# Which gate/up tiles of an expert get landing places, and the order in which SyncE asks for weights

## The chip, the cores and the metric

One core of one Trainium2 chip. The metric is the device time of one execution in microseconds (us); lower is better. Engines are named as in the profile: PE is TensorE (matmuls), PEld its weight loads, DVE VectorE, ACT ScalarE, POOL GpSimd, SP SyncE. SPq is SP's instruction stream, in which it issues DMAs and waits for semaphores. The granted clock of PE (PEclk) is a share of 2.4 GHz; its other level is 1.2 GHz (0.5).

## What is computed

One step of a decoder layer for 256 prompt tokens and 8 sample tokens: projections, block-sparse attention over a paged cache, memory attention, a short convolution, an output projection, and then a mixture of experts, which is what matters here:

```python
logits = xt @ w_router + b_router          # 264 tokens, 32 experts, top 4
def expert_block(xb, e):                   # a block of tokens of expert e
    gu = xb @ w_gate_up[e] + b_gate_up[e]  # 1024 x 2048, float32
    g, u = split(gu); g = min(g, 7); u = clip(u, -7, 7)
    return ((u + 1) * g * sigmoid(1.702 * g)) @ w_down[e] + b_down[e]   # 1024 x 1024
```

All 32 experts are used, so 8 MB of gate/up weights and 4 MB of down weights of each are read from HBM once: 384 MB in all.

## The kernel before

The weights of an expert are cut into pieces of 1 MB, 128 partitions of 8 KB each: eight gate/up tiles (k = 0 to 7, each 128 of the 1024 input rows) and four down tiles. There is one home for each: `gate_up_w[:, k, :]` and `down_tiles[:, k, :]`, used by every expert in turn. Three further places of 1 MB, `staged`, are landing places (the profile calls them pages_a, since they lie in a buffer that held cache pages before): a gate/up tile of the next expert can be fetched into one while the current expert still needs the home, and POOL copies it home (L1521) when the home is free.

The tokens of an expert come in blocks of up to 32. The number of blocks depends on the routing; this input makes 51 blocks, numbered 0 to 50, of 32 experts, numbered 0 to 31. PE begins each block with a bias matmul (L934, four instructions), so the starts of the L934 groups number the blocks, and where SP's wait for the last block of an expert ends tells how many blocks the expert has: expert 5 has four (8 to 11), expert 6 three (12 to 14), expert 7 one (15), expert 16 three (25 to 27), expert 23 three (37 to 39); ten others have two, and eighteen, expert 7 among them, have one.

PE's order in block i is fixed: bias; gate/up tiles 0, 1, 2 (L943, 8 matmuls each); the turned hidden rows of block i-1 (L969); tile 3; the down matmuls of block i-1 (L992, four down tiles of 8 matmuls); tile 4; in every second block the gather of the next token rows (L915, L919, L927) around tile 5; in every fourth block a sum over tokens (L1004) behind tile 5; tiles 6 and 7. Then DVE and ACT make the hidden rows of block i (L1952 to L1959). So the down tiles of an expert are free only after tile 3 of the first block of the next expert, and the down matmuls of the expert's own blocks but the last stand inside its next block.

`gu_used` and `dn_used` count tiles that PE has finished, `gu_in[k]` and `dn_in[k]` tiles that are at home, `stage_in` tiles that have landed in a landing place. SP issues all weight DMAs in one stream, in program order: a wait holds back everything behind it. For expert e it asked for
- S(e): tiles 0 to 2 into the landing places (L530), each as soon as the same tile of expert e-1 is at home,
- H(e): tiles 3 to 7 into their homes (L519), each as soon as the last block of expert e-1 has used tile k,
- D(e): the four down tiles (L523), each as soon as the last block of expert e-1 has used it.

POOL copies tile k home when it has landed and the last block of expert e-1 has used tile k. For expert 1 all eight tiles go home directly. After the last expert come the final down matmuls, the sums over tokens and a layer norm.

Of the kernel before, what the change touches and what calls it, by code (L numbers as in the profile page):

```python
# [32 lines left out]
PARTS = 128  # L33
# [14 lines left out]
def layer_kernel(nc, x_prompt, x_sample, cache_k, cache_v, cache_mem_k, cache_mem_v, state_conv, page_table,  # L48
# [8 lines left out]
    KC = D // PARTS  # L57
# [12 lines left out]
    E = w_router.shape[2]  # L70
# [5 lines left out]
    MAX_BLOCKS = E + (T * TOPK) // (SLOTS + 1)  # L76
# [3 lines left out]
    QUARTER = D // 4  # L80
    DK = FF // (2 * PARTS)
    STAGED = 3
    QSCALE = HD ** -0.5
    ALPHA = 2.0 ** 0.25
    EPS = 1e-5
# [11 lines left out]
    with ctx:  # L97
        def sb(name, shape, dt=F32):
            return ctx.enter_context(nc.sbuf_tensor(name, shape, dt))

        def sem(name):
            return ctx.enter_context(nc.semaphore(name))
# [3 lines left out]
        gate_up_w = sb("gate_up_w", [PARTS, KC, 2 * FF])  # L106
# [16 lines left out]
        last_block = block_table[:, ENTRIES:ENTRIES + E]  # L123
# [66 lines left out]
        ln2_gain, ln2_bias = RA[:, 6 * D:7 * D], RA[:, 7 * D:8 * D]  # L190
        staged = RA[:, 0:STAGED * 2 * FF].rearrange("p (k n) -> p k n", k=STAGED)
        assert STAGED * 2 * FF <= 6 * D
        rb = {"n": 0}
# [183 lines left out]
        gu_in = [sem(f"gate_up_in{k}") for k in range(KC)]  # L377
        stage_in, STAGE_IN = (w_q_in, w_k_in, w_v_in)[0:STAGED], 16
        dn_in = [sem(f"down_in{k}") for k in range(DK)]
# [67 lines left out]
        def _(sp):  # L447
# [33 lines left out]
            gu_k = w_gate_up[0].rearrange("e (k p) n -> e p k n", p=PARTS)  # L481
# [29 lines left out]
            load_gate_up(0, 1)  # L511
            sp.wait_ge(table_ready, 1)

            def load_expert(e, first):

                last = sp.value_load(last_block[0:1, bass.ds(e - 1, 1)], min_val=0, max_val=MAX_BLOCKS - 1)
                for k in range(first, KC):
                    sp.wait_ge(gu_used, last * KC + (k + 1))
                    sp.dma_start(gate_up_w[:, k, :],  # L519
                                 gu_k[bass.ds(e, 1), :, k, :].rearrange("a p n -> (a p) n")).then_inc(gu_in[k], 16)  # L520
                for k in range(DK):
                    sp.wait_ge(dn_used, last * DK + (k + 1))
                    sp.dma_start(down_tiles[:, k, :],  # L523
                                 dn_k[bass.ds(e, 1), :, k, :].rearrange("a p n -> (a p) n")).then_inc(dn_in[k], 16)

            load_expert(1, 0)
            with sp.Fori(2, E) as e:
                for k in range(STAGED):
                    sp.wait_ge(gu_in[k], e * 16)
                    sp.dma_start(staged[:, k, :],  # L530
                                 gu_k[bass.ds(e, 1), :, k, :].rearrange("a p n -> (a p) n")).then_inc(stage_in[k], 16)
                load_expert(e, STAGED)

            last_no = sp.value_load(n_blocks[0:1, 1:2], min_val=E - 1, max_val=MAX_BLOCKS - 1)
            sp.wait_ge(gu_used, last_no * KC + 4)
# [563 lines left out]
        def _(act):  # L1099
# [5 lines left out]
            for i, (kind, n) in enumerate(tiles):  # L1105
# [8 lines left out]
                elif kind == "proj":  # L1114
                    dst, src = p_cols[:, n, :], src[:, 0:T]
                    if n < CK or CM <= n < CB:
                        scale = QSCALE
                elif kind == "mt":
# [227 lines left out]
        def _(pool):  # L1346
# [83 lines left out]
            for h in range(HEADS):  # L1430
                last = pool.tensor_scalar(head_slope_eye[:, h, :], ident, -2.0 ** (-8.0 * (h + 1) / HEADS), None, ALU.mult)
# [83 lines left out]

            with pool.Fori(2, E) as e:
                last = pool.value_load(last_block[0:1, bass.ds(e - 1, 1)], min_val=0, max_val=MAX_BLOCKS - 1)
                for k in range(STAGED):
                    pool.wait_ge(stage_in[k], e * 16 + (STAGE_IN - 16))
                    pool.wait_ge(gu_used, last * KC + (k + 1))  # L1520
                    pool.tensor_copy(gate_up_w[:, k, :], staged[:, k, :]).then_inc(gu_in[k], 16)  # L1521

            pool.wait_ge(ln2_in, 32)
            pool.wait_ge(final_centered, 1)
# [566 lines left out]
```

## Time and profile before

| | |
|---|---|
| median of 3 runs | 1324.04 us (1320.74 to 1330.34) |
| the profiled execution | 1330.0 us, of which the span of its instructions 1328.3 us |
| mean granted clock of PE | 0.872 |
| PE busy, POOL busy | 1026.0 us (77%), 326.0 us (25%) |
| DMA | 499.13 MB, mean 376 GB/s |

The weight stream of the experts begins at about 319 us and its last piece lands shortly after 1300 us. Busy times are of the whole span; whether an engine or the DMA sets the pace is read stretch by stretch.

### The profile page before, as it was taken

How to read it: one execution, taken by the hardware profiler on the slowest of the kernel's cores; microseconds unless marked ns; L12 is line 12 of the kernel's file. 1: busy time of each engine (PE TensorE's matmuls, PEld its weight loads, DVE VectorE, ACT ScalarE, POOL GpSimd, SP SyncE). 2: the span in 40 equal slices, each digit the busy share in tenths (PEclk: the TensorE clock that was granted, in tenths of full speed). 3: DMA queues.
4: the chain of work that ended last, by engine and by line, in shares of the span. 5: the costliest groups of instructions: out<-in, count | busy, mean ns of one | idle time of the engine just before them, and what ended most of it. 6: DMA issues, size and time to landing. Idle time of an engine off the chain costs nothing.

```text
span 1328.3 us, 20414 instructions
## 1 busy us (share of the span) xinstructions
PE 1026.0 (77%) x7278; PEld 399.1 (30%) x7279; DVE 558.8 (42%) x952; ACT 229.0 (17%) x504; POOL 326.0 (25%) x228
## 2 busy tenths in 40 slices
PE   7997678986995899855466559966779975958956
PEld 5775343433331233211012113221212321222313
DVE  1699775438441445521112114522415451234414
ACT  1212352222211111200000101100111110101112
POOL 2576731204611110112221111111112102221110
PEclk9999588987997999977777769977989997889979
DMA  9986889898999949699999999899999989999992
GB/s 362 398 316 248 340 331 330 356 370 338 396 422 422 422 185 363 274 422 421 422 422 422 422 422 422 324 411 422 421 422 422 386 343 423 421 422 422 422 422 100
DMA packets 72404, 499.13 MB, mean 376 GB/s; under 512 B 7357, under 2 KB 7930, under 8 KB 19034
## 3 DMA queue, kind: packets, MB, share of 16 engines
q1 hardware_dynamic: 66336, 429.88, 79.1%
q0 software_dynamic: 4688, 67.26, 12.7%
q10 hardware_dynamic: 1354, 1.65, 0.3%
q8 instruction: 16, 0.26, 0.1%
q14 instruction: 10, 0.08, 0.0%
HBM read 496.06 MB, written 2.71 MB: 375 GB/s over the span
## 4 chain that ended last, share of the span: by engine, by line
DMA 41%; PE 36%; DVE 8%; POOL 6%; issue 5%; SPq 3%; ACT 1%; POOLq 0%; ACTq 0%; DVEq 0%
DMA pages_a<-in_w_gate_up 28%; PE bank L943 12%; PE bank L992 10%; DMA down_w<-in_w_down 7%; POOL gate_up_w L1521 3%; DMA gate_up_w<-in_w_gate_up 2%; DVE down_w L1583 2%; PE bank L727 2%; PE bank L816 2%; SPq L530 1%; PE bank L1004 1%; DMA pages_b<-in_cache_k,page_row 1%; PE bank L969 1%; PE bank L599 1%; DMA pages_b<-in_cache_v,page_row 1%
## 5 line engine op out<-in xcount | busy, mean ns | idle before, releaser
L943 PE MATMUL bank<-gate_up_w,pages_b 128*32 128x512 f32 x3264 | 446.5, 655 | 214.5 <-POOL gate_up_w L1521 208.4
L1521 POOL COPY gate_up_w<-pages_a 128x2048 f32<-128x2048 f32 x90 | 171.4, 1910 | 763.4 <-DMA pages_a<-in_w_gate_up 632.2
L1927 DVE TENSOR_TENSOR pages_b<-bank,work 32x512 f32<-32x512 f32 x100 | 68.4, 684 | 471.2 <-ACT work L1290 469.5
L943 PEld LDWEIGHTS bank<-gate_up_w,pages_b 128*32 128x32 f32 x3264 | 90.1, 114 | 456.2 <-POOL gate_up_w L1521 283.1
L992 PE MATMUL bank<-down_w,pages_b 128*32 128x512 f32 x1632 | 188.3, 594 | 12.2 <-DMA down_w<-in_w_down 12.2
L1290 ACT ACTIVATE work<-bank 32x512 f32<-32x512 f32 x100 | 58.8, 588 | 225.5 <-PE bank L992 224.3
L992 PEld LDWEIGHTS bank<-down_w,pages_b 128*32 128x32 f32 x1632 | 50.7, 110 | 145.6 <-issue 115.1
L1284 ACT ACTIVATE pages_b<-bank 128x256 f32<-128x256 f32 x51 | 19.5, 383 | 376.5 <-PE bank L969 376.5
L1952 DVE TENSOR_SCALAR pages_b<-bank 128x256 f32<-128x256 f32 x51 | 21.6, 424 | 143.4 <-PE bank L943 143.4
L599 PE MATMUL bank<-x_cols,gate_up_w 128*128 128x264 f32 x256 | 61.0, 400 | 0.6 <-ACT x_cols L1128 0.6
L599 PEld LDWEIGHTS bank<-x_cols,gate_up_w 128*128 128x128 f32 x256 | 49.9, 197 | 13.1 <-issue 2.3
L1295 ACT ACTIVATE pages_b<-pages_b 128x256 f32<-128x256 f32 x51 | 21.2, 417 | 177.7 <-DVE pages_b L1952 177.7
L1583 DVE TENSOR_REDUCE down_w<-pages_b 128x32 f32<-128x2048 f32 x20 | 45.3, 2280 | 2.4 <-POOL pages_b L1420 2.2
L1004 PE MATMUL bank<-pages_b 128*128 128x264 f32 x192 | 45.9, 393 | 0.0
L1420 POOL TENSOR_TENSOR pages_b<-pages_b,gate_up_w 128x2048 f32<-128x2048 f32 x8 | 36.1, 4527 | 33.7 <-ACT gate_up_w L1134 25.1
L1577 DVE TENSOR_TENSOR pages_b<-pages_b,bank 128x2048 f32<-128x2048 f32 x12 | 27.4, 2279 | 38.9 <-ACT gate_up_w L1134 25.9
L1935 DVE TENSOR_TENSOR pages_b<-pages_b,bank 128x264 f32<-128x264 f32 x96 | 41.2, 430 | 4.9 <-PE bank L1004 3.6
L1004 PEld LDWEIGHTS bank<-pages_b 128*128 128x128 f32 x192 | 35.3, 189 | 15.7 <-issue 10.1
L727 PE MATMUL bank<-gate_up_w,x_cols 128*128 128x512 f32 x64 | 31.0, 640 | 3.5 <-DVE x_cols L1773 3.5
L915 PE MATMUL bank<-x_cols,pages_b 128*64 128x512 bf16 x200 | 31.5, 395 | 2.3 <-POOLq L1512 2.3
L969 PEld LDWEIGHTS bank<-consts,pages_b 128*128 128x128 f32 x102 | 16.1, 206 | 55.1 <-issue 28.7
L1956 DVE SCALAR_TENSOR_TENSOR pages_b<-pages_b 128x256 f32<-128x256 f32 x51 | 29.2, 573 | 5.7
(370 smaller groups left out, 1060.8 us busy)
## 6 DMA issues: line engine op xcount, KB each, us to landing
gate_up_w<-in_w_gate_up SPq DMA_DIRECT2D x166, 1024.0 KB, 15.3
down_w<-in_w_down SPq DMA_DIRECT2D x128, 1024.0 KB, 10.8
pages_a<-in_w_gate_up SPq DMA_DIRECT2D x90, 1024.0 KB, 16.3
gate_up_w<-in_w_in SPq DMA_DIRECT2D x4, 2048.0 KB, 18.8
gate_up_w<-in_w_out SPq DMA_DIRECT2D x1, 4096.0 KB, 18.3
pages_a<-in_w_in SPq DMA_DIRECT2D x1, 2048.0 KB, 25.8
pages_a<-in_w_mem_kv SPq DMA_DIRECT2D x1, 2048.0 KB, 27.7
down_w<-in_cache_mem_v SPq DMA_DIRECT2D x1, 2048.0 KB, 16.7
```

The source lines that it names most:

```text
L599: last = pe.matmul(out[:, 0:T], w, x_cols[:, k, :], start=(k == 0), stop=(k == KC - 1))
L727: last = pe.matmul(banks[half][0:rows, :], o_cols[:, j, c * PARTS:c * PARTS + rows], w_o[:, j, half * HALF:(half + 1) * HALF], start=(j == ...
L915: pe.matmul(p_gather[half * PAIR:(half + 1) * PAIR, :], slot_hot_b[:, c, :], x_pieces[c][piece][:, half * HALF:(half + 1) * HALF], start=( ...
L943: last = pe.matmul(p_gu[side][g * SLOTS:(g + 1) * SLOTS, :], xg_t[:, k % 4, k // 4, side * SLOTS:(side + 1) * SLOTS], gate_up_w[:, k, :].r ...
L992: last = pe.matmul(p_down[at_row:at_row + SLOTS, :], hid_t[:, r, k, :], down_rows[:, k, r, h * HALF:(h + 1) * HALF], start=(k == 0), stop= ...
L1004: pe.matmul(bank[5 + u % 3][:, 0:T], quad_rows[:, u * PARTS:(u + 1) * PARTS], slot_weight_t, start=True, stop=True).then_inc(sum_ready, 1)
L1290: act.activation(down_part[h * PAIR:h * PAIR + SLOTS, :], bank[1][h * PAIR + SLOTS:(h + 1) * PAIR, :], ACT.Copy)\
L1420: pool.tensor_tensor(pages, pages, q_wide[b % 4].unsqueeze(1).broadcast_to([PARTS, 4, AW]), ALU.mult)\
L1521: pool.tensor_copy(gate_up_w[:, k, :], staged[:, k, :]).then_inc(gu_in[k], 16)
L1583: last = dve.tensor_reduce(scores[:, 4 * q:4 * q + 4, b * HEADS:(b + 1) * HEADS], page_quarter(b, q).rearrange("p (g h d) -> p g h d", g=4 ...
L1927: dve.tensor_tensor(quad_rows[block * SLOTS:(block + 1) * SLOTS, h * HALF:(h + 1) * HALF], bank[1][h * PAIR:h * PAIR + SLOTS, :], down_par ...
L1935: dve.tensor_tensor(expert_sum[:, u, :], expert_sum[:, u, :], bank[5 + u % 3][:, 0:T], ALU.add)\
```

## The change

The landing places serve tiles 5, 6 and 7 in place of 0, 1 and 2, and tiles 0 to 4 go home directly. And SP's order is another: with the letters of above, before it was

S(e), H(e), D(e), S(e+1), H(e+1), D(e+1), ...

and now it is, for e = 1 to 30,

S(e+1), D(e), H(e+1), S(e+2), D(e+1), H(e+2), ..., and D(31) at the end.

Each DMA waits for the same kind of event as before, for its own tile. The number of DMAs, their size and the number of POOL copies are the same. Two values are loaded into registers for each expert in place of one. The core of the diff:

```diff
+    HOMED = KC - STAGED
...
-            def load_expert(e, first):
-                last = sp.value_load(last_block[0:1, bass.ds(e - 1, 1)], min_val=0, max_val=MAX_BLOCKS - 1)
-                for k in range(first, KC):
+            def load_next_homed(e, tiles_k):
+                last = last_of(e)
+                for k in tiles_k:
                     sp.wait_ge(gu_used, last * KC + (k + 1))
                     sp.dma_start(gate_up_w[:, k, :],
-                                 gu_k[bass.ds(e, 1), ...]).then_inc(gu_in[k], 16)
+                                 gu_next[bass.ds(e, 1), ...]).then_inc(gu_in[k], 16)
+            def load_next_staged(e):
+                for k in range(HOMED, KC):
+                    sp.wait_ge(gu_in[k], e * 16 + 16)
+                    sp.dma_start(staged[:, k - HOMED, :], gu_next[bass.ds(e, 1), ...]).then_inc(stage_in[k - HOMED], 16)
+            def load_downs(e):
+                last = last_of(e - 1)
                 for k in range(DK):
                     sp.wait_ge(dn_used, last * DK + (k + 1))
                     sp.dma_start(down_tiles[:, k, :], dn_k[bass.ds(e, 1), ...]).then_inc(dn_in[k], 16)
-            load_expert(1, 0)
-            with sp.Fori(2, E) as e:
-                for k in range(STAGED):
-                    sp.wait_ge(gu_in[k], e * 16)
-                    sp.dma_start(staged[:, k, :], gu_k[bass.ds(e, 1), ...]).then_inc(stage_in[k], 16)
-                load_expert(e, STAGED)
+            load_next_homed(0, range(KC))
+            with sp.Fori(1, E - 1) as e:
+                load_next_staged(e)
+                load_downs(e)
+                load_next_homed(e, range(HOMED))
+            load_downs(E - 1)
...
-                for k in range(STAGED):
-                    pool.wait_ge(stage_in[k], e * 16 + (STAGE_IN - 16))
+                for k in range(HOMED, KC):
+                    pool.wait_ge(stage_in[k - HOMED], e * 16 + (STAGE_IN - 16))
                     pool.wait_ge(gu_used, last * KC + (k + 1))
-                    pool.tensor_copy(gate_up_w[:, k, :], staged[:, k, :]).then_inc(gu_in[k], 16)
+                    pool.tensor_copy(gate_up_w[:, k, :], staged[:, k - HOMED, :]).then_inc(gu_in[k], 16)
```

## Rows read from the trace of the kernel before

**Rows 1.** The page, part 2: what the DMA moved in forty slices of 33.2 us

```profile
GB/s 362 398 316 248 340 331 330 356 370 338 396 422 422 422 185 363 274 422 421 422 422 422 422 422 422 324 411 422 421 422 422 386 343 423 421 422 422 422 422 100
```

**Rows 2.** Stretches of the span: length, busy per engine, PEclk, DMA share, GB/s

```profile
340.00:366.00 26.00, 23.73 (x204) 7.44 (x196) 10.12 (x22) 4.82 (x10) 12.71 (x8) 0.93 0.96 386
366.00:476.00 110.00, 91.15 (x752) 29.79 (x748) 39.94 (x85) 16.20 (x35) 17.04 (x9) 0.94 1.01 422
476.00:512.00 36.00, 35.33 (x321) 11.29 (x317) 21.22 (x35) 8.23 (x18) 5.76 (x3) 1.00 0.42 155
550.00:838.00 288.00, 182.32 (x1336) 51.85 (x1336) 68.14 (x151) 30.51 (x65) 51.12 (x27) 0.77 1.01 422
838.00:870.00 32.00, 31.32 (x266) 11.29 (x258) 20.58 (x35) 5.50 (x12) 5.76 (x3) 1.00 0.80 308
1056.00:1088.00 32.00, 31.33 (x266) 11.43 (x262) 20.70 (x34) 5.90 (x13) 5.76 (x3) 1.00 0.78 301
```

**Rows 3.** DMA issues, 497.5 to 502 us: one tile alone, us to landing

```profile
gate_up_w<-in_w_gate_up SPq DMA_DIRECT2D x1, 1024.0 KB, 4.8
```

**Rows 4.** Timeline of SP: start, us, count of issues

```profile
540.83 7.19 SPq L519 DMA_DIRECT2D gate_up_w<-in_w_gate_up  x5
...
823.37 1.49 SPq L530 DMA_DIRECT2D pages_a<-in_w_gate_up  x3
845.63 9.69 SPq L519 DMA_DIRECT2D gate_up_w<-in_w_gate_up  x5
```

**Rows 5.** Timeline of PE, blocks 26 and 27, of expert 16

```profile
835.96 1.07 PE L992 MATMUL bank<-down_w,pages_b 128*32 128x512 f32 x8 [1.02 <-DMA down_w<-in_w_down]
836.84 3.62 PE L943 MATMUL bank<-gate_up_w,pages_b 128*32 128x512 f32 x32
840.28 0.40 PE L934 MATMUL bank<-work,small 96*32 96x512 bf16 x4
840.50 2.76 PE L943 MATMUL bank<-gate_up_w,pages_b 128*32 128x512 f32 x24
...
844.36 1.07 PE L943 MATMUL bank<-gate_up_w,pages_b 128*32 128x512 f32 x8
845.24 3.62 PE L992 MATMUL bank<-down_w,pages_b 128*32 128x512 f32 x32
848.68 1.04 PE L943 MATMUL bank<-gate_up_w,pages_b 128*32 128x512 f32 x8
...
851.28 1.07 PE L943 MATMUL bank<-gate_up_w,pages_b 128*32 128x512 f32 x8
```

**Rows 6.** The chain in order of time: down tile 3 of expert 5

```profile
460.54 14.08 DMA down_w<-in_w_down
```

**Rows 7.** Timeline of PE, start of block 14, the last of expert 6

```profile
535.69 2.76 PE L943 MATMUL bank<-gate_up_w,pages_b 128*32 128x512 f32 x24
```

**Rows 8.** Timeline of POOL: copies of expert 17's tiles

```profile
841.70 5.76 POOL L1521 COPY gate_up_w<-pages_a 128x2048 f32<-128x2048 f32 x3 [26.06 <-PE bank L943]
```

**Rows 9.** Timeline of PE, block 50, the last, and the end

```profile
1284.75 1.06 PE L943 MATMUL bank<-gate_up_w,pages_b 128*32 128x512 f32 x8
1285.64 3.62 PE L992 MATMUL bank<-down_w,pages_b 128*32 128x512 f32 x32
1289.07 2.76 PE L943 MATMUL bank<-gate_up_w,pages_b 128*32 128x512 f32 x24
1292.94 1.07 PE L943 MATMUL bank<-gate_up_w,pages_b 128*32 128x512 f32 x8 [1.11 <-DMA gate_up_w<-in_w_gate_up]
...
1303.76 4.02 PE L992 MATMUL bank<-down_w,pages_b 128*32 128x512 f32 x32
```

**Rows 10.** Timeline of PE, block 18, the only one of expert 10

```profile
631.75 1.94 PE L943 MATMUL bank<-gate_up_w,pages_b 128*32 128x512 f32 x8 [12.14 <-POOL gate_up_w L1521]
...
639.03 3.62 PE L992 MATMUL bank<-down_w,pages_b 128*32 128x512 f32 x32
...
647.05 1.06 PE L943 MATMUL bank<-gate_up_w,pages_b 128*32 128x512 f32 x8 [1.42 <-DMA gate_up_w<-in_w_gate_up]
```

More of the change, by code:

```diff
@@ L512, in _, with last_of @@
             sp.wait_ge(table_ready, 1)
-            def load_expert(e, first):
-                last = sp.value_load(last_block[0:1, bass.ds(e - 1, 1)], min_val=0, max_val=MAX_BLOCKS - 1)
-                for k in range(first, KC):
+            def last_of(e):
+                return sp.value_load(last_block[0:1, bass.ds(e, 1)], min_val=0, max_val=MAX_BLOCKS - 1)
+            gu_next = w_gate_up[0, 1:E].rearrange("e (k p) n -> e p k n", p=PARTS)
+            def load_next_homed(e, tiles_k):
+                last = last_of(e)
+                for k in tiles_k:
                     sp.wait_ge(gu_used, last * KC + (k + 1))
                     sp.dma_start(gate_up_w[:, k, :],
-                                 gu_k[bass.ds(e, 1), :, k, :].rearrange("a p n -> (a p) n")).then_inc(gu_in[k], 16)
+                                 gu_next[bass.ds(e, 1), :, k, :].rearrange("a p n -> (a p) n")).then_inc(gu_in[k], 16)
+            def load_next_staged(e):
+                for k in range(HOMED, KC):
+                    sp.wait_ge(gu_in[k], e * 16 + 16)
+                    sp.dma_start(staged[:, k - HOMED, :],
+                                 gu_next[bass.ds(e, 1), :, k, :].rearrange("a p n -> (a p) n")).then_inc(stage_in[k - HOMED], 16)
+            def load_downs(e):
+                last = last_of(e - 1)
                 for k in range(DK):
@@ L524, in load_expert @@
                                  dn_k[bass.ds(e, 1), :, k, :].rearrange("a p n -> (a p) n")).then_inc(dn_in[k], 16)
-            load_expert(1, 0)
-            with sp.Fori(2, E) as e:
-                for k in range(STAGED):
-                    sp.wait_ge(gu_in[k], e * 16)
-                    sp.dma_start(staged[:, k, :],
-                                 gu_k[bass.ds(e, 1), :, k, :].rearrange("a p n -> (a p) n")).then_inc(stage_in[k], 16)
-                load_expert(e, STAGED)
+            load_next_homed(0, range(KC))
[4 more added lines that the diff above has]
+            load_downs(E - 1)
             last_no = sp.value_load(n_blocks[0:1, 1:2], min_val=E - 1, max_val=MAX_BLOCKS - 1)
```

## The prediction

> **What bounds the kernel now.** I read the slices of the page first [rows 1]: from the twelfth on the DMA moves 422 GB/s in most of them, and there is no higher figure that lasts. In the stretches of the table [rows 2] the same state reads as a DMA share of 1.01. There PE waits for weights: it is busy 182 us of 288 between 550 and 838 us. So the time is the bytes at 422 GB/s (2.49 us for a tile of 1.049 MB) plus the time in which the stream stands still, plus the tail behind its last gate/up tile. An edit that moves no byte can only change the last two.
>
> With a share of 1.01 as full, the stream stands still for 26 x (1 - 0.96/1.01) = 1.3 us in 340 to 366, 36 x (1 - 0.42/1.01) = 21.0 us in 476 to 512, 6.7 us in 838 to 870 and 7.3 us in 1056 to 1088 [rows 2]. The slices show one more hole, about 10 us around 535 [rows 1]. All but the first lie where an expert has three or four blocks: all that may be prefetched is there, and SP waits for the last block to free a home. PE is then busy without a break (35.3 us of 36, granted clock 1.00).
>
> How such a hole is made is seen at expert 16. In block 26, its second, PE waited for down tile D(16)3 until 835.96 [rows 5]; PE then did tiles 4 to 7, block 27 began, and once its tile 3 was used SP issued H(17) at 845.63 [rows 4], 9.67 us after the landing. A tile issued into an empty queue lands after 4.8 us [rows 3], 2.3 more than its transfer. Behind D(16)3 three landing tiles were queued (823.37), 7.46 us of work. Hole: 9.67 + 2.3 - 7.46 = 4.5 us. Then SP had only tile 3 free: tile 4 starts 848.68 - 844.36 = 4.32 us after it, since the down matmuls lie between, and one transfer covers 2.49 of that: another 1.8 us. Sum 6.3 us, against 6.7 and 7.3 from the stretches, so the reckoning holds.
>
> **The change part by part.**
>
> Bytes, DMAs and copies: as many as before, so nothing. The second register load is made before SP's wait, so the wait hides it; uncovered it would be well under 1 us an expert.
>
> Restart of the stream. H(e+1) now begins with tile 0, not 3. In block 27 tile 0 starts at 840.50, tile 3 at 844.36 [rows 5]: 3.86 us sooner, and three more homes follow at PE's pace, so the 1.8 us between tiles 3 and 4 goes too. A gain of 5.7 us a hole, as far as this goes.
>
> Place of D(e) in the stream. S(e+1) now stands ahead of D(e): D(e) lands three tiles, 7.46 us, later in the stream. An expert of two blocks or more needs it in its second block, and there PE already waits for it (the 1.02 us at 835.96 [rows 5]; the chain runs through D(5)3 too, 460.54 + 14.08 = 474.62 [rows 6]). And behind D(e) there is now nothing queued but H(e+1), which needs PE. For expert 16: from the landing of D(16)3 to the start of tile 0 of block 27 is 840.50 - 835.96 = 4.54 us, from a tile's start to SP's issue 845.63 - 844.36 = 1.27 us, so 5.8 us; with the 2.3 us the hole is 8.1 us. Next in the order is S(18), which waits for the copy of tile 5 of expert 17. That tile starts at 851.28 [rows 5], so it is used about 852.4; a copy takes 5.76/3 = 1.92 us [rows 8], so S(18) goes out about 854.5. The five home tiles, begun with an issue at 841.77, last 12.4 us, until 854.2: 0.3 us more. So 8.4 us against 6.3 by the same reckoning (+2.1), or against the measured 6.7 and 7.3 (+1.4 in the mean). I take +1.8 each for experts 16 and 23: +3.6 us. Bounds 0.5 and 2.5 each.
>
> The Trainium skill, DMA: Bandwidth & Descriptors (Anatomy of one DMA), gives about 2.0 us fixed plus bytes at 436 GB/s for another issuing path; that would make 4.4 of the 4.8 us and each hole 0.4 us shorter, in both kernels. The row is used.
>
> Experts 5 and 6. From 475 to 557 us PE is the bound; what counts is when the stream starts again in the last block of expert 6 and from where, and in both kernels it starts with five home tiles to go. PE comes later by the later landing of D(5)3: 7.46 less the 1.3 us of early holes, which go because S(2) and D(1) now stand ahead of H(2); so 6.2 us (5.2 if I read the hole from the 386 GB/s [rows 2]). H(7) goes out at 535.69 [rows 7] + 1.27 + 6.2 = 543.2 us; before it was 540.83 [rows 4] plus the 1.8 us lost after its first tile, 542.6. +0.6 us, between -0.4 and +2.5 (D(6) would come 8.0 us later against PE's 6.2, if PE should meet it).
>
> Everywhere else the question is whether SP stands at a wait until the queue is dry. One block an expert: D(e) waits for the first down matmuls, 0.89 + 1.27 = 2.2 us after tile 3 starts [rows 9], while tile 4 and S(e+1) (9.9 us) are on the way; less the 2.3 us, 5.4 us to spare. Two blocks: once D(e)3 is there, tile 5 starts 3.4 us later (from the fourth down tile, 845.24 + 3 x 0.87 = 847.84, to 851.28 [rows 5]) and is copied 3.1 us after that; five home tiles cover 12.4 us: 12.4 - 2.3 - 6.5 = 3.6 us to spare. So nothing. Down spacing (0.86 us) is far below a transfer.
>
> The tail. The fifth piece from the end of the stream was tile 7 of expert 31 (used at 1292.94 [rows 9]); now it is tile 4. Call its landing L. Tile 3 starts at L - 2.49; the down matmuls of block 49 follow 0.89 us later and last 3.43 us (1285.64 to 1289.07 [rows 9]), so tile 4 starts at L + 1.83 and tile 7, three tiles of 0.87 on, at L + 4.5. Before, tile 7 started at L. From there the end follows in both: DVE, then the last down matmuls 10.8 us later (1303.76). D(31) waits for block 49's down matmuls and so leaves 2 us of hole, but its last tile lands at L + 11.9, needed from L + 15.3 on. +4.5 us.
>
> Sum: 3.6 + 0.6 + 4.5 = +8.7 us on the 1330.0 us of the profiled execution (span 1328.3), 0.65%; on the median of the runs 1324.04 that is **1332.6 us**, say 1332. About 1% (13 us) is what a measurement here can tell from no change, so I forecast "same", on the slow side.
>
> **The rivals.**
>
> *Faster: the earlier restart counts in full.* If PE's pace in the multi-block experts isn't held by D(e), the three holes that matter (experts 6, 16, 23) lose 5.7 us each: -17.1 + 4.5 = -12.6, 1311 us. It needs D(e) to be early in the second block. Against it: PE waits for it now, and it moves back by 7.46 us. 8 in 100.
>
> *Slower: PE at half clock while tiles trickle in.* After its idle time PE runs at half clock (tile 0 of block 18 took 1.94 us, not 1.06) and was back at full clock when the down matmuls came, 3.62 us long [rows 10]. Now tiles 0 to 4 arrive 2.49 us apart, with idle time between, ahead of the down matmuls. Should the clock stay at 1.2 GHz there, tile 3, down and tiles 4 to 7 double: the tail grows by 0.9 + 3.4 + 2.6 = 6.9 us. In experts 5, 16 and 23 PE then ends tile 3 at 9.2 us after tile 0 landed (3 x 2.49 + 1.7), down at 16.1, tiles 4 to 7 at 23.1, with a gather at about 28; the second block's tiles 0 to 3 take 4 us, so its fourth down tile is due at 30 to 35 us, against D(e)3 at 11 x 2.49 = 27.4 us: some 5 us late, three times. 1324 + 8.7 + 6.9 + 15 = 1355 us; with half of it 1343. It decides by the clock when tile 3 is used. Against it: at 647.05 a tile came after 1.42 us of idle time and took 1.06 us, full clock. 12 in 100. [...]
>
> *Slower: SP stuck at the copies.* If the copies come over 3.6 us later than reckoned, each of the ten two-block experts makes a hole; 5 us late gives 14 us, 1347 us. Copies have been steady at 1.9 us. 3 in 100.
>
> **How the numbers follow.** Forecast 77 in 100, rivals 8, 12 and 3. With all lower bounds the sum is 1.0 - 0.4 + 4.5 = +5, with the upper ones +12; the medians of three runs stray by some 4 us. The forecast's own range is thus 1322 to 1341. To leave out no more than 2 in 10 it is stretched part of the way to both neighbours, 1318 to 1344. Slower by over 1% (above 1337.3): the two slow rivals, 0.15. Faster by over 1% (below 1310.8): over half of the first, 0.05. Within: 0.80.
>
> **What would show it.** Stretches: no hole at 340 to 366; one hole of some 8 us in each of experts 16 and 23, longer than before and in one piece, begun when the last down tile lands. PE's waits for down_w in second blocks longer, by several us in all; SP's for L943 restarted at tile 0. In the last block down between tiles 3 and 4, and tile 7 some 4.5 us after tile 4 landed. Wrong if holes at 16 and 23 shrink, if L992 runs at 6.9 us behind tile 3, or if small holes recur with every expert.

## The result and the profile after

The changed kernel takes 1338.11 us (median of 4 runs, 1337.04 to 1346.72) against 1323.12 us (1320.74 to 1330.34): ratio 1.0118, 95% interval 1.0061 to 1.0176. It is slower, by about 15 us where 8.7 were forecast: clear of the scatter, inside the range (1318 to 1344), and just over the 1% that I had taken as the bound of "no change". The profiled execution took 1338.15 us, span 1336.4.

The page after, part 2, and three groups of part 5 (out<-in, shapes, count | busy, mean ns | idle time before them and what ended it):

```profile
GB/s 363 393 315 254 368 348 291 394 366 339 417 419 416 412 118 368 309 421 422 421 422 421 422 422 422 277 424 422 422 421 423 331 382 422 422 403 422 421 384 100
...
L1538 POOL COPY gate_up_w<-pages_a 128x2048 f32<-128x2048 f32 x90 | 173.3, 1956 | 763.3 <-PE bank L960 763.3
...
L1976 DVE TENSOR_TENSOR pages_b<-pages_b 128x256 f32<-128x256 f32 x51 | 70.5, 1383 | 1.7
...
L986 PE MATMUL bank<-consts,pages_b 128*128 128x128 f32 x102 | 27.2, 352 | 12.5 <-DVE pages_b L1976 12.5
```

The last group in the kernel before, where it is L969:

```profile
L969 PE MATMUL bank<-consts,pages_b 128*128 128x128 f32 x102 | 27.7, 357 | 2.7 <-DVE pages_b L1959 2.7
```

The full rate is the same 422 GB/s as in [rows 1]. The slices are low at the same long experts: slice 15 has 118 where it had 185, slice 26 has 277 where it had 324, and the pairs 16 and 17, 32 and 33 come to about what they did. A small dip is new, slice 36 with 403. The copies no longer wait for a landing but for PE, always. L1976 is DVE's product of the hidden rows (L1959 before, where its median was 0.425 us): here its mean is 1.38 us, since 30 of the 51 begin during a copy and take 1.99 us; before, only 4 did. PE's idle time before L986, where it waits for that product, is 12.5 us against 2.7. That I had not seen coming.

The stretches that answer to [rows 2] (length, busy of PE, PEld, DVE, ACT, POOL, PEclk, DMA share, GB/s):

```profile
340.00:366.00 26.00, 21.39 (x176) 6.44 (x172) 10.48 (x18) 4.23 (x9) 9.37 (x6) 0.93 1.01 417
...
472.00:512.00 40.00, 40.00 (x362) 12.72 (x358) 15.67 (x34) 8.50 (x19) 3.14 (x2) 1.00 0.41 168
526.00:550.00 24.00, 24.00 (x219) 7.56 (x215) 8.38 (x21) 5.20 (x11) 0.00 (x0) 1.00 0.52 212
838.00:870.00 32.00, 30.98 (x280) 9.71 (x276) 17.06 (x33) 6.28 (x14) 5.76 (x3) 1.00 0.69 270
1056.00:1088.00 32.00, 30.80 (x280) 9.60 (x276) 17.33 (x33) 6.28 (x14) 5.76 (x3) 1.00 0.72 283
...
1170.00:1182.00 12.00, 10.98 (x102) 3.51 (x98) 5.96 (x10) 1.85 (x6) 5.76 (x3) 1.00 0.96 365
```

Two more of the kernel before:

```profile
530.00:550.00 20.00, 19.33 (x180) 6.04 (x172) 13.84 (x22) 4.61 (x10) 6.49 (x3) 1.00 0.46 172
862.00:868.00 6.00, 6.00 (x43) 3.48 (x36) 4.42 (x10) 1.18 (x2) 0.00 (x0) 1.00 0.95 320
```

Read as before (length x (1 - share/1.01)), the stream stands still for 0.0, 23.8, 11.6, 10.1 and 9.2 us; before it was 1.3, 21.0, 10.9 (530 to 550, share 0.46), 6.7 and 7.3. With 0.6 us of a new small hole at 1170 to 1182 that is 8.1 us more. The tail is 4.1 us longer (below). The weight stream began at 315.77 us here and at 319.04 before; counted from there to the end of the span the change costs 1020.6 - 1009.3 = 11.4 us in the two profiled executions. (Their front parts, which the change doesn't touch, differ by the other 3.3 us.)

This reading has a weakness. The share counts the time that packets take, and it stays near full where the rate does not: in 862 to 868 of the kernel before it is 0.95 at only 320 GB/s. So the share hides part of a hole in which pieces trickle in, and the kernel before has more of those. Counting pieces is safer. Both kernels fetch the same 384 pieces of 1 MB, 12 for each expert, so the landing of the n-th piece can be compared, with time counted from 315.77 and 319.04. By that count the changed kernel falls behind by 0.5 us up to the 25th piece (experts 0 and 1), gains 1.5 at the early hole, and loses 3.8 at experts 5 and 6, 2.2 at expert 16, 1.0 at expert 23 and 1.3 at the new small hole around 1173. At the fifth piece from the end (landed at 1296.85, before 1292.89) it is 7.2 us behind. With the tail's 4.1 that is the 11.4 us.

At expert 16, the timeline of SP and that of PE (start, us, count, [idle before <- what ended it]):

```profile
829.37 2.90 SPq L541 DMA_DIRECT2D down_w<-in_w_down  x4
850.04 7.77 SPq L526 DMA_DIRECT2D gate_up_w<-in_w_gate_up  x5
862.16 4.17 SPq L533 DMA_DIRECT2D pages_a<-in_w_gate_up  x3
```

```profile
810.67 1.06 PE L1009 MATMUL bank<-down_w,pages_b 128*32 128x512 f32 x8 [1.02 <-DMA down_w<-in_w_down]
813.16 1.65 PE L1009 MATMUL bank<-down_w,pages_b 128*32 128x512 f32 x8 [1.43 <-DMA down_w<-in_w_down]
814.57 3.07 PE L960 MATMUL bank<-gate_up_w,pages_b 128*32 128x512 f32 x16
...
826.81 0.50 PE L986 MATMUL bank<-consts,pages_b 128*128 128x128 f32 x2 [0.76 <-DVE pages_b L1976]
...
841.71 3.62 PE L1009 MATMUL bank<-down_w,pages_b 128*32 128x512 f32 x32
845.14 3.62 PE L960 MATMUL bank<-gate_up_w,pages_b 128*32 128x512 f32 x32
848.58 0.40 PE L951 MATMUL bank<-work,small 96*32 96x512 bf16 x4
848.80 2.76 PE L960 MATMUL bank<-gate_up_w,pages_b 128*32 128x512 f32 x24
```

SP restarts H(17) 1.24 us after tile 0 of block 27 starts (1.27 were used). But PE met D(16) without a wait at 841.71: D(16)3 landed at 842.93 and was used from 844.3 on. The chain runs not through it but through D(15)3 and from there through PE:

```profile
797.97 15.15 DMA down_w<-in_w_down
```

PE was late itself. It had lost time twice since D(15)3 landed at 813.12. That down tile took 1.65 us and the two gate/up tiles behind it 3.07, where the same work took 1.07 and 1.90 us before: behind waits of 1.02 and 1.43 us for single down tiles its clock was at 1.2 GHz for a moment (granted clock of 800 to 820: 0.91), 1.8 us in all. And at 826.81 it waited 0.76 us for DVE's slow product. So H(17) goes out 7.1 us after D(16)3 landed, not the 5.8 of the forecast.

The small hole at 1173 also begins with single down tiles and the half clock, at an expert of two blocks. PE, in the expert's last block:

```profile
1156.49 1.07 PE L1009 MATMUL bank<-down_w,pages_b 128*32 128x512 f32 x8
1158.98 1.07 PE L1009 MATMUL bank<-down_w,pages_b 128*32 128x512 f32 x8 [1.42 <-DMA down_w<-in_w_down]
1161.46 1.79 PE L1009 MATMUL bank<-down_w,pages_b 128*32 128x512 f32 x8 [1.42 <-DMA down_w<-in_w_down]
1163.95 1.94 PE L1009 MATMUL bank<-down_w,pages_b 128*32 128x512 f32 x8 [0.69 <-DMA down_w<-in_w_down]
1165.65 1.93 PE L960 MATMUL bank<-gate_up_w,pages_b 128*32 128x512 f32 x8
```

The granted clock of 1158 to 1174 is 0.79. Tile 5 starts at 1169.61, 5.7 us behind the fourth down tile where 3.4 were reckoned, and its copy lets S(e+2) go out at 1172.92.

The tail, from the timeline of PE, against [rows 9]:

```profile
1294.46 1.07 PE L960 MATMUL bank<-gate_up_w,pages_b 128*32 128x512 f32 x8 [0.98 <-DMA gate_up_w<-in_w_gate_up]
1295.34 3.62 PE L1009 MATMUL bank<-down_w,pages_b 128*32 128x512 f32 x32
1298.78 3.62 PE L960 MATMUL bank<-gate_up_w,pages_b 128*32 128x512 f32 x32
```

Tile 3 starts as it lands, tile 4 would land 2.49 us on, at L = 1296.95. Down stands between them; tile 7, the last of the four at 1298.78, starts at 1301.4, L + 4.45. From L to the end are 39.5 us, before 35.4 (1292.94 to 1328.3).

### The profile page after: what moved, and what is told of

It reads as the page before. It is cut to its first block, busy times and chain, and to the rows that moved or that the text cites. A ratio compares the mean times of both kernels' runs of the same rounds, so it can differ in the third digit from the quotient of the medians.

```text
span 1336.4 us, 20537 instructions
## 1 busy us (share of the span) xinstructions
PE 1031.2 (77%) x7278; PEld 401.2 (30%) x7279; DVE 588.4 (44%) x952; ACT 228.8 (17%) x504; POOL 327.8 (25%) x228
## 3 DMA queue, kind: packets, MB, share of 16 engines
q10 hardware_dynamic: 1354, 1.65, 0.3%
## 4 chain that ended last, share of the span: by engine, by line
PE 40%; DMA 39%; DVE 10%; issue 4%; POOL 3%; SPq 3%; ACT 1%; ACTq 0%; DVEq 0%; POOLq 0%
DMA gate_up_w<-in_w_gate_up 27%; PE bank L960 13%; PE bank L1009 11%; DMA down_w<-in_w_down 9%; DVE down_w L1600 2%; PE bank L744 2%; PE bank L1021 2%; DVE pages_b L1976 2%; PE bank L833 2%; PE bank L932 1%; SPq L526 1%; PE bank L616 1%; DMA pages_b<-in_cache_v,page_row 1%; PE bank L986 1%; POOL pages_b L1526 1%
## 5 line engine op out<-in xcount | busy, mean ns | idle before, releaser
L1009 PE MATMUL bank<-down_w,pages_b 128*32 128x512 f32 x1632 | 196.8, 613 | 26.3 <-DMA down_w<-in_w_down 26.2
L1976 DVE TENSOR_TENSOR pages_b<-pages_b 128x256 f32<-128x256 f32 x51 | 70.5, 1383 | 1.7
L1973 DVE SCALAR_TENSOR_TENSOR pages_b<-pages_b 128x256 f32<-128x256 f32 x51 | 34.8, 682 | 5.7
L986 PE MATMUL bank<-consts,pages_b 128*128 128x128 f32 x102 | 27.2, 352 | 12.5 <-DVE pages_b L1976 12.5
L986 PEld LDWEIGHTS bank<-consts,pages_b 128*128 128x128 f32 x102 | 16.1, 206 | 63.1 <-DVE pages_b L1976 41.1
```

Source lines behind the costliest of these rows:

```text
L986: last = pe.transpose(p_hid_t[:, r * PARTS:(r + 1) * PARTS], hid.rearrange("p (c r) -> p r c", r=2)[:, r, :], ident[:, :])
L1009: last = pe.matmul(p_down[at_row:at_row + SLOTS, :], hid_t[:, r, k, :], down_rows[:, k, r, h * HALF:(h + 1) * HALF], start=(k == 0), stop= ...
L1976: dve.tensor_tensor(hid, up_v, sig_v, ALU.mult).then_inc(hd_ready, 1)
```

## Experiments

All ratios are to the kernel before, in the same job.

**Order alone, tiles alone.** The change has two halves; each was undone.

```diff
 # order only: landing places for tiles 0 to 2, as before
-                for k in range(HOMED, KC):     # S(e+1), and POOL's copies
+                for k in range(STAGED):
...
-                load_next_homed(e, range(HOMED))
+                load_next_homed(e, range(STAGED, KC))
```

> The changed kernel with tiles 0 to 2 in the landing places again; only the new order S(e+1), D(e), H(e+1) is kept. Theory (D(e) late in the stream sets PE, and PE sets when H(e+1) may start): the holes at experts 16 and 23 are 9.67 + 2.3 = 12.0 us plus 1.8 us behind the first tile, about 14 us each against 9 to 10 in the changed kernel, and each two-block expert adds a hole of some 2 us between tiles 3 and 4, since down tile 3 and the release of home tile 4 lie one behind the other with only one transfer between. In all some 35 to 40 us over the kernel before, ratio 1.03. Rival (the order is harmless, the loss comes from the new tiles' copies): ratio 1.00, with holes as before. No expectation that it beats the kernel before.

Measured: 1385.55 us, ratio 1.0435 (1.0382 to 1.0488). Stretches, and PE's waits (us in total, times, longest):

```profile
864.00:886.00 22.00, 19.47 (x176) 6.10 (x180) 12.00 (x14) 4.13 (x8) 5.76 (x3) 1.00 0.42 148
970.00:978.00 8.00, 7.45 (x58) 2.02 (x54) 1.37 (x2) 2.16 (x4) 0.00 (x0) 0.80 0.67 253
```

```profile
PE bank L1009 <- DMA down_w<-in_w_down: 61.2, 51, 4.5
```

The hole at expert 16 is 12.9 us in this stretch (14 were expected); between tiles 3 and 4 at a two-block expert 2.7 us stand still; PE waits for down tiles 61.2 us, 26.2 in the changed kernel. The theory had the kinds and places right and the sum somewhat low (3% against 4.4%).

```diff
 # tiles only: the order of before
+                load_downs(e)
                 load_next_staged(e)
-                load_downs(e)
                 load_next_homed(e, range(HOMED))
```

> The changed kernel with the order of before, D(e) ahead of S(e+1); only the landing tiles 5 to 7 are kept. Theory: D(e) can be asked for only after tile 3 and the first down matmuls of the block whose tile 4 is the last thing in the queue, so the stream runs dry for some 2 us with every expert (about 55 to 60 us in all, ratio 1.04 to 1.045), while the single holes at experts 16 and 23 shrink to about 4 us, because D(e) lands three tiles earlier. Rival (prefetching the last tiles is a gain by itself and the order costs): ratio 0.99, no small holes.

Measured: 1396.96 us, ratio 1.0515 (1.0469 to 1.0560).

```profile
600.00:610.00 10.00, 10.00 (x72) 3.23 (x65) 1.98 (x4) 1.56 (x3) 0.00 (x0) 0.84 0.78 304
628.00:640.00 12.00, 9.55 (x74) 2.37 (x72) 0.45 (x1) 1.42 (x3) 0.00 (x0) 0.90 0.85 344
...
878.00:890.00 12.00, 12.00 (x118) 3.73 (x114) 5.99 (x11) 1.98 (x4) 0.00 (x0) 1.00 0.77 304
```

The small hole is there with every expert (2.3 and 1.9 us here), and that at expert 16's restart falls to 2.9 us, as D(e) comes three tiles earlier. The time is above what was expected (ratio 1.04 to 1.045). So either half alone costs about four times what both cost together: the new order is what the new tiles need, since S(e+1) is the only work that SP can ask for while D(e) waits for the down matmuls.

**When the copies run.**

```diff
+                pool.wait_ge(hd_ready, last + 1)
                 for k in range(HOMED, KC):
                     pool.wait_ge(stage_in[k - HOMED], e * 16 + (STAGE_IN - 16))
```

> The changed kernel, but POOL copies the three landed tiles only when the hidden rows of the block before are made, so that no copy runs beside DVE's last step on them. Theory (the copies slow DVE's product, 0.42 to 2.0 us, and PE waits for it in the stretches where PE is the bound): that product takes 0.42 us again, PE's waits for it go from 12.5 us to near 0, and the holes before experts 7, 17 and 24 start to end 1 to 2 us sooner each; but the landing places come free 4 us later, which makes the small hole at S(e+2) in those three places 3 to 4 us, and some at two-block experts. Sum between -2 and +10 us against the changed kernel's 1338. Rival (DVE's product is slow for another reason): it stays at 2.0 us.

Measured: 1382.47 us, ratio 1.0408 (1.0370 to 1.0446). DVE's product is back at a median of 0.425 us, none of it beside a copy, and PE's waits for it are gone, so POOL's copies are what slows it. The price was far beyond what I expected: +44 us by the medians (38 by the two ratios) against -2 to +10. A two-block expert, from the stretches and SP's waits:

```profile
976.00:990.00 14.00, 14.00 (x118) 5.91 (x108) 10.48 (x19) 2.25 (x5) 6.00 (x3) 1.00 0.64 242
```

```profile
SPq L533 <- POOL gate_up_w L1539: 260.2, 87, 9.5
```

Here 5.1 us stand still where the changed kernel has nothing. SP waited up to 9.5 us for a copy with everything else behind it. The copies started 3.8 to 7.7 us (median 4.6) after tile 5 was used, against 0.16 in the changed kernel. This is the third rival's mechanism brought about on purpose: I had put 3.6 us to spare at two-block experts, and such a delay goes through it at once. I should have applied that figure to my own experiment. By the count of pieces about 29 us of the loss lie at the two-block experts, some 3 us each, and 15 at experts 5, 6, 16 and 23.

**The product with one operand in PSUM.**

```diff
+        sig_v = bank[3][:, 2 * PARTS:4 * PARTS]
         final = ((bank[6], bank[7]), (bank[0], bank[4]), (bank[2], bank[3]))
```

> The changed kernel with the sigmoid rows in PSUM (free columns of the bank that holds the turned hidden rows), so that DVE's product reads one operand from SBUF and one from PSUM; nothing else differs. Theory (two SBUF operands of DVE collide with POOL's copy): the product takes about 0.45 us even while a copy runs, PE's waits for it go from 12.5 us to under 4, and the time falls by 2 to 5 us from 1338, since only the waits in the stretches where PE is the bound count (2.8 us in 476 to 560, 1.8 us each in 800 to 870 and 1020 to 1090). Rival (these waits are hidden by the weight stream): same time within 1 us, though the waits go.

Measured: 1335.96 us, ratio 1.0077 (1.0049 to 1.0106). Groups by line:

```profile
L1977 DVE TENSOR_TENSOR pages_b<-pages_b,bank 128x256 f32<-128x256 f32 x51 | 21.5, 421 | 1.7
...
L987 PE MATMUL bank<-consts,pages_b 128*128 128x128 f32 x102 | 27.1, 350 | 0.4 <-DVE pages_b L1977 0.4
```

The product takes 0.42 us with the copies where they were, and PE's waits for it are gone (12.5 us to 0.4). The time falls by 2 us in the medians and 0.4% in the ratios, whose intervals overlap, so this pair alone doesn't show a gain; the next pairs test it again.

**One landing tile behind D(e) instead of ahead.**

```diff
-                load_next_staged(e)
+                load_next_staged(e, range(HOMED, KC - 1))
                 load_downs(e)
+                load_next_staged(e, range(KC - 1, KC))
```

> The changed kernel, but D(e) is asked for ahead of the third landing tile: tiles 5 and 6 of e+1, D(e), tile 7 of e+1, H(e+1). Theory (each tile that stands ahead of D(e) makes the holes of the long experts 2.49 us longer, as D(e) sets PE): the holes at experts 16 and 23 fall from 9.5 and 8.4 us to about 7, and the time by 2 to 5 us against the changed kernel (ratio to the kernel before about 1.009 instead of 1.012). There are two transfers and tile 4 left to cover the wait for the down matmuls, 7.5 - 2.2 - 2.3 = 3 us to spare, so no small holes. Rival (D's place is indifferent): holes and time as in the changed kernel. Rival (the cover is too thin): a hole of about 1 us with every expert, ratio 1.03.

Measured: 1333.06 us, ratio 1.0069 (1.0044 to 1.0095). The stretch 838 to 876 in this kernel, and the same of the changed one:

```profile
838.00:876.00 38.00, 36.25 (x310) 12.72 (x306) 19.27 (x38) 6.64 (x14) 9.13 (x5) 1.00 0.81 327
```

```profile
838.00:876.00 38.00, 36.98 (x319) 13.15 (x312) 20.86 (x41) 7.45 (x16) 7.65 (x4) 1.00 0.74 295
```

7.5 us still against 10.2: 2.7 us less for one tile of 2.49 us. No small holes came. At the long experts PE waits for the slow product as in the changed kernel (six times, 6.3 us), so that is not what changed. The place of D(e) sets most of these holes: with three tiles ahead of it 10.2 us, with two 7.5, with none (tiles only) about 3 at the restart. At expert 16 part of the gain is something else: the granted clock of 800 to 820 is 1.00 here against 0.91, so the half clock behind D(15) did not come. The time fell by 5 us in the medians; the intervals of the two ratios overlap, and it is the traces that carry this reading.

**The PSUM operand in the kernel before, and both together.** The edit of the fourth experiment on the kernel before; and on the kernel of the fifth.

> The kernel before the change with only the sigmoid rows in PSUM. In it POOL's copies of tiles 0 to 2 meet DVE's product in a few blocks only (4 waits of PE, 2.7 us in all). Theory: product always 0.42 us, time 0 to 3 us less than before, ratio 0.998 to 1.0, so the slow product is an effect of which tiles are copied. Rival (the product in PSUM helps whatever is copied): as much as in the changed kernel, 2 to 5 us.

> The changed kernel with both: sigmoid rows in PSUM, and D(e) ahead of the third landing tile. Theory: the two gains stand beside each other, 4 to 8 us less than 1338, ratio to the kernel before 1.003 to 1.008; what is left is the tail (4 us) and the rest of the longer holes. Rival (they remove the same wait): no better than the better one of the two.

Measured, in one job with the fifth: before with the sigmoid in PSUM 1320.76 us, ratio 0.9975 (0.9957 to 0.9993); both edits on the changed kernel 1327.98 us, ratio 1.0030 (1.0008 to 1.0052). The two gains stand beside each other: 1.0118 falls to 1.0077 with the one, to 1.0069 with the other, and to 1.0030 with both, 10 us less than 1338 where 4 to 8 were expected. The intervals of 1.0069 and 1.0030 just overlap, but the two kernels ran in one job (10 and 12 runs), and their difference, 5.1 us in the medians, is clear of zero: its 95% interval is about 1.5 to 9.7 us. That is what the PSUM operand is worth there. In the kernel before it is worth 2.9 us (0.25%), just beyond what I expected, and that kernel is the fastest of the study. Whether it is worth less there than in the changed kernel can't be told. So the rival, that it helps whatever is copied, stands.

The fair partner of the last kernel is therefore the one before with the same operand, and against that it is 7.2 us slower (1327.98 against 1320.76), not 4. In their two traces the count of pieces finds no difference in the holes (0.1 us from the 9th piece to the fifth from the end). From there to the end it is 40.7 us against 33.8. So with D(e) one tile sooner and the product fast, all that is left of the change lies behind the fifth piece from the end. The same stretch takes 35.4 us in the kernel before, and 39.6 to 40.9 in the changed kernel and the two with one edit, so the forecast 4.5 us for the tail stand within these 4 to 7. No run tried the tail by itself.

## Why the prediction held, and where it was short

*Bound and kinds of terms.* Right: no byte moved, the rate stayed 422 GB/s, nearly all of the change is in the holes at the long experts and in the tail.

*Place of D(e) and the restart.* Right in mechanism: later D(e) eats the earlier restart; moving D(e) by one tile took about one tile off the hole. The rival "the earlier restart counts in full" is out, since no hole at a long expert shrank. The sum of 3.6 us held: by the shares experts 16 and 23 cost +3.4 and +1.9 us, by the safer count of pieces 2.2 and 1.0, 3.2 together. But the steps to it were off in both kernels and cancelled, which is luck. Before, the reckoning gave 6.3 us a hole and was confirmed by shares that hide part of it; by the landings at expert 16 the stream lost 9.8 us, 2.2 of them at D(17). In the changed kernel it lost 12.0 for a forecast of 8.4: 9.5 before H(17), since PE came late, and 2.5 before S(18), put at 0.3.

*Experts 5 and 6.* The early hole is gone, as forecast (-1.5 by the count, -1.3 forecast), but the next two cost 3.8 us: +2.3 for a forecast of +0.6. This is the largest miss among the terms. What made PE later there than reckoned was not tested.

*The tail.* +4.1 us measured for +4.5, by the steps given (tile 7 at L + 4.45 for L + 4.5).

*Small holes elsewhere.* Forecast: nothing. There is one, 1.3 us at 1173, and by the trace two errors of the reckoning lie behind it. PE was 2.2 us late by the half clock behind the down tiles. And the spare time was reckoned too large: I took a piece issued 2.3 us before the queue is dry to be in time. In the changed kernel's trace, of the 348 pieces issued 4 us or more before the one in front had landed, all but two came within 0.2 us of their turn. Of the five issued 2.6 to 3.5 us before, one was in time and four came 1.4 to 2.8 us late: S(7) at 510.94, S(18) at 862.16, S(25) at 1081.5 and the one at 1172.92. So the 3.6 us to spare at a two-block expert were nearer 2 (an estimate: 3.6, less what 3.5 to 4 us of work ahead are above 2.3).

One sentence of the parts was wrong as it stands: "bytes, DMAs and copies: as many as before, so nothing". As many, but at another time. Copies of tiles 5 to 7 follow those tiles' use, and that is just when DVE makes the hidden rows, so the product slowed from 0.42 to 2.0 us (median) and PE waited 12.5 us for it, not 2.7. Half of these waits stand where PE waits for weights anyway. In the stretches of the long experts, where PE is the bound, they are 6.3 us against 2.7 (all four waits of the kernel before lie there), so at most 3.6 us of the loss is theirs. With the PSUM operand in both kernels the ratio between them is 1.0077/0.9975 = 1.0102, against 1.0118 without: 2 us of the 15, which these intervals don't tell from nothing.

The half clock behind down tiles that arrive singly, 1.8 us of PE's time before expert 16's hole and 2.2 us ahead of the small hole at 1173, was a piece of the half-clock rival at another place than I had put it: not at tile 3 (which ran at 1.06 us in the last block). The full price of that rival, 1355 us, did not come.

On the median the forecast lacked 6 us of 15. The two profiled executions differ by 11.4 us: 4.1 of tail (4.5 forecast) and 7.2 of holes (4.2 forecast). The 3 us too few are 1.7 at experts 5 and 6, 1.3 at the small hole and 0.5 before the 25th piece, less 0.4 at experts 16 and 23. The other 4 us of the median are within the scatter of the runs (interval 8 to 23 us).

## What to carry to other kernels

Prefetching is set by the place of each transfer in the one stream, against the moment at which its room comes free and the moment at which it is needed: which piece gets the extra room and in what order the queue asks have to be chosen together, as either half alone cost 4 to 5%. A wait in a queue needs other work already issued that lasts longer than the wait; reckon that spare time in microseconds, since what goes beyond it costs with every turn of the loop that has such a wait (some 3 us at each two-block expert with the late copies). An equal number of copies need not be an equal cost: look what else runs at their new time, and whether anything waits for it. And compare holes by the landings of equal pieces: a busy share near 1 can stand beside a rate of three quarters.

## What the runs showed of the hardware

A DVE product of two 128x256 float32 operands in SBUF took 0.42 us alone and 1.99 to 2.02 us when it began during a POOL copy of 128x2048 float32 (30 of 51 in the changed kernel, 4 in the kernel before). Such a product began 0.37 us after its copy (364.55 against 364.18) and ended 0.27 us after it. With one operand in PSUM it took 0.42 us always (51 of 51 between 0.420 and 0.423). The Trainium skill, GPSIMD Engine Reference (Specifications), says that POOL's SBUF interfaces are shared with VectorE, with contention for DVE instructions that have two SBUF inputs; the trace agrees. It also shows that either side can pay. In the changed kernel the copies beside the slow product took 2.04 to 2.09 us, not 1.89, and in the kernel before with the PSUM operand a copy that began at 497.79, during another DVE instruction (L1892, 496.15 to 498.95), took 2.92 us.

PE's clock fell also behind waits of only 1.02 and 1.43 us, for two down tiles in a row: the second, at 813.16, took 1.65 us, not 1.06. Behind waits of 1.42, 1.42 and 0.69 us the last two down tiles took 1.79 and 1.94 us (1161.46, 1163.95). At 1294.46, after a similar wait of 0.98 us, the tile took 1.07 us. What decides between them, these runs don't settle. The Trainium skill, TensorE: Matmul & The Clock Gate (HAM oscillation), describes such a loss for a loop that waits about 3 to 5 us for DMA behind every tile; the waits here were shorter, and the loss came now and then, not with every tile.
